# Expert down weights loaded from the scalar engine's DMA queue, in a two-layer trunk with a mixture of experts

## The chip, the cores and the metric

The kernel runs on one core of a Trainium2 chip. The metric is the device time of one execution in microseconds (us). Most executions agree within 0.3%.

## The reference

An input of 512 tokens by 1024 goes through two layers. Each layer has a mixer (eight heads of forgetting attention, four heads of retention) and then a mixture of experts, which is where the change lies. Everything is float32.

```python
def expert_block(args):
    xblk, e = args
    a = jax.nn.silu(xblk @ w_expert_gate[e]) * (xblk @ w_expert_up[e])
    return a @ w_expert_down[e]
...
out = jax.ops.segment_sum(yb * w_buf.astype(yb.dtype)[:, None], tok_buf, num_segments=N)
```

Each layer has 32 experts in 4 groups. A token takes one group and in it two experts. `w_expert_gate` and `w_expert_up` are 1024 x 512 per expert, `w_expert_down` is 512 x 1024: 2 MB each (2048 KB), 6 MB per expert, 192 MB per layer.

## The kernel before

A layer runs in two stages. In the first, the mixer, the weights are streamed as 29 slabs of 512 KB, and DMA is mostly idle. In the second, the expert stage, the kernel goes through all 32 experts in their order, with up to 64 tokens each. All the weights of all experts are read, whatever the routing.

The weights of an expert lie in one of three slots (`RING = 3`, slot e % 3), each with a part for gate, one for up and one for down. Each part has a semaphore of its own, `s_w[slot][0..2]`. Experts 0 to 2 are loaded ahead, while the mixer ends. For e from 3 on, each part of the slot is loaded as soon as TensorE has read it for expert e - 3: gate after `s_gh` (gate product done), up after `s_gu` (up product done), down after `s_yf` (down product done). SP issues these loads in `load_expert`, in that order, all into SP's one hardware queue.

What an expert does on the engines, in order:

- TensorE (`expert` in the PE block): waits for gate weights, gate product; waits for up weights, up product (both L1642); the first half of the spread of the expert before (L1618); transposes the hidden values (L1651) and the next input (L1610); waits for down weights, down product (L1658, ends with `s_yf`); the second half of the spread.
- ScalarE: silu of the gate product (L942, after `s_gh`), then, after `s_yf`, `y_hi`, the rounded weighted output (L951).
- VectorE: the gated product (L1307), copies, `y_lo`, the rest of the output (L1311, after `y_hi`), and the adds of the spread into the residual (L1326).
- GpSimd: gathers the input rows of a later expert (L702), through a DMA queue of its own (software_dynamic in the profile).

The spread of expert e needs `y_hi` and `y_lo` of e and stands one expert later on TensorE, behind the up product of e + 1. After expert 30 each engine reads whether some expert has more than 64 tokens and further blocks are needed; expert 31 comes behind that. At the end of layer 0 SP also loads the first two slabs of layer 1.

A gate or up load is cut by the shapes into 128 contiguous pieces of 16 KB (one per partition), a down load into 256 of 8 KB (two per partition). All queues are served by the same 16 DMA engines of the core.

Of the kernel before, what the change touches and what calls it, by code (L numbers as in the profile page):

```python
# [14 lines left out]
P = 128  # L15
# [7 lines left out]
NE = NG * EPG  # L23
# [18 lines left out]
RING = 3  # L42
# [231 lines left out]
def trunk_kernel(nc, x, norm_mix_w, w_in, fox_forget_b, w_out, norm_ffn_w, w_router_group, b_router_group,  # L274
                 w_router_expert, b_router_expert, w_expert_gate, w_expert_up, w_expert_down, norm_final_w,
                 const, rope, decay, number, out):
    with ExitStack() as ctx:
# [3 lines left out]
        def sem(name):  # L281
            return ctx.enter_context(nc.semaphore(name))
# [30 lines left out]
        def at(start, n, parts=P):  # L313
            return area[0:parts, start:start + n]
# [4 lines left out]
        def split(name, start, shape):  # L319
# [28 lines left out]
        wexp = [(at(s * EXPERT, 2 * KC * DE).rearrange("p (g c n) -> p g c n", g=2, c=KC),  # L348
                 at(s * EXPERT + 2 * KC * DE, (DE // P) * D).rearrange("p (c n) -> p c n", n=D))
                for s in range(RING)]  # L350
# [115 lines left out]
        s_w = [[sem(f"slot{s}_{n}_loaded") for n in ("gate", "up", "down")] for s in range(RING)]  # L466
# [6 lines left out]
        s_yf = sem("down_done")  # L473
# [33 lines left out]
        def spread_use(layer, e, t):  # L507

            return 2 * (layer * NE + e) + t // 2 + 1
# [5 lines left out]
        def _(sp):  # L515
# [5 lines left out]
            def load_slab(layer, n):  # L521

                g = layer * NU + n
                if g >= RAW:
                    sp.wait_ge(s_wlo, g - RAW + 1)
                c = COLUMN[UNITS[n]]
                if UNITS[n][0] in ("fv", "rv"):
                    r = 2 * P * UNITS[n][1]
                    sp.dma_start(slab[g % RAW].rearrange("p c n -> p (c n)").rearrange("p (c n) -> p c n", c=2),
                                 w_in[layer, r:r + 2 * P, c:c + 512].rearrange("(c p) n -> p c n", p=P)  # L530
                                 ).then_inc(s_slab[g % RAW], 16)
                else:
                    sp.dma_start(slab[g % RAW], w_in[layer, :, c:c + P].rearrange("(c p) n -> p c n", p=P)
                                 ).then_inc(s_slab[g % RAW], 16)
# [23 lines left out]
            def down_rows(layer, e):  # L558

                return w_expert_down[layer, bass.ds(e, 1), :, :].rearrange("a (b p j) n -> p (a b) (j n)", b=2, p=P)  # L560
# [11 lines left out]
            def load_down(layer, e, slot):  # L572
                sp.dma_start(wexp[slot][1].rearrange("p (b j) n -> p b (j n)", b=2), down_rows(layer, e)
                             ).then_inc(s_w[slot][2], 16)

            for layer in range(DEPTH):
                if layer == 0:
                    for n in range(RAW):
                        load_slab(layer, n)
                    sp.dma_start(tokn[:, :], number).then_inc(s_tokn, 16)  # L580
                if layer > 0:
                    sp.wait_ge(s_yf, layer * NE)
                    sp.dma_start(at(DK0, RH * T), decay).then_inc(s_decay, 16)
                    for i in range(4):
                        sp.wait_ge(s_sf[i], spread_use(layer - 1, NE - 1, NT - 1))
                    sp.dma_start(at(CS0, 2 * T), rope).then_inc(s_rope, 16)
                for n in range(RAW, NU):
                    load_slab(layer, n)
                    if layer == 0 and n == 6:
                        sp.dma_start(at(CS0, 2 * T), rope).then_inc(s_rope, 16)  # L590
                        sp.dma_start(at(DK0, RH * T), decay).then_inc(s_decay, 16)
                    if layer == 0 and n in (8, 10):
                        load_router(n // 2 - 4)
                    if layer == 0 and n in (12, 14):
                        load_norms(n // 2 - 6)
                def load_w_out(i):
                    sp.dma_start(wo[i], w_out[layer, :, 512 * i:512 * (i + 1)].rearrange("(c p) n -> p c n", p=P)
                                 ).then_inc(s_wo[i], 16)


                is_full(sp, UNITS[-1], layer)
                for half in range(2):
                    load_w_out(half)
                load_rows(layer, 0, 0, 1)

                sp.wait_ge(s_ret, RH * (layer + 1))
                load_gate_up(layer, 1, 1)
                load_down(layer, 1, 1)

                is_full(sp, ("wo", 3, 0), layer)  # L610
                load_rows(layer, 0, 0, 0)
                load_rows(layer, 2, 2, 0)


                is_full(sp, ("wo", 3, 1), layer)
                load_down(layer, 0, 0)
                load_rows(layer, 2, 2, 1)


                sp.wait_ge(s_gat[0], 16 * (layer * len(range(0, NE, 3)) + 1))  # L620
                load_down(layer, 2, 2)

                def load_expert(e, slot):

                    for i, used in enumerate((s_gh, s_gu)):
                        sp.wait_ge(used, e + (layer * NE - RING + 1))
                        load_rows(layer, e, slot, i)
                    sp.wait_ge(s_yf, e + (layer * NE - RING + 1))
                    load_down(layer, e, slot)

                for e in range(RING, NE):
                    load_expert(e, e % RING)

                sp.wait_ge(s_yf, (layer + 1) * NE - 2)
                if layer + 1 < DEPTH:
                    for n in range(RAW):
                        load_slab(layer + 1, n)
                else:
                    sp.dma_start(at(FW0, D), norm_final_w.rearrange("(a n) -> a n", a=1).broadcast_to([P, D])
                                 ).then_inc(s_fw, 16)  # L640

                sp.wait_ge(s_more, layer + 1)
                n_more = sp.value_load(ovn[0:1, 0:1], min_val=0, max_val=NOV)
                sp.wait_ge(s_yf, (layer + 1) * NE - 1)
                o = ov[layer]
                with sp.If(n_more > 0):
                    with sp.Fori(0, NOV) as j:
                        with sp.If(n_more > j):
                            ex = sp.value_load(ove[0:1, bass.ds(j, 1)], min_val=0, max_val=NE - 1)
                            sp.wait_ge(o["idx"], j + 1)  # L650
                            for i, weight in enumerate((w_expert_gate, w_expert_up)):
                                sp.dma_start(wexp[0][0][:, i, :, :].rearrange("p c n -> p (c n)"),
                                             weight[layer, bass.ds(ex, 1), :, :]
                                             .rearrange("a (p c) n -> p (a c n)", p=P)
                                             ).then_inc(o["weights"], 16)
                            sp.dma_start(wexp[0][1].rearrange("p (b j) n -> p b (j n)", b=2), down_rows(layer, ex)
                                         ).then_inc(o["weights"], 16)
# [83 lines left out]
        def _(act):  # L741
# [27 lines left out]
            for layer in range(DEPTH):  # L769
# [25 lines left out]
                for s in STEPS:  # L795
                    kind = s[0]
                    if kind == "normT":

                        c = s[1]
                        b, n = result(s, layer)  # L800
# [18 lines left out]
                    elif kind == "fq":  # L819
                        b, n = result(s, layer)  # L820
# [3 lines left out]
                    elif kind in ("fv", "rv"):  # L824
# [5 lines left out]
                        if s[1] == 3:  # L830
                            dst = fv if kind == "fv" else rv
                            for t in range(NT):
                                b, n = result(("v", kind, t), layer)
                                is_full(act, ("v", kind, t), layer)
                                nc.scalar.activation(dst[:, t, :], bank[b][:, :], ACT.Copy).then_inc(freed[b], 2)
                    elif kind in ("rq", "rk"):

                        b, n = result(s, layer)
# [9 lines left out]
                    elif kind == "rg":  # L848
                        b, n = result(s, layer)
# [11 lines left out]
                    elif kind == "S":  # L861
                        m, qb = s[1], s[2]
                        for h in (2 * m, 2 * m + 1):
                            srow += 1
                            b, n = result(("S", h, qb), layer)
# [7 lines left out]
                    elif kind == "PT":  # L873
                        h, j = s[1], s[2]
                        b, n = result(s, layer)
# [3 lines left out]
                    elif kind == "PV" and s[2] == NT - 1:  # L879
                        m = s[1]  # L880
                        b, n = result(("O", m), layer)
# [16 lines left out]
                    elif kind == "RV":  # L898

                        r = s[1]  # L900
                        b, n = result(s, layer)
# [6 lines left out]
                    elif kind == "RN":  # L908
                        r = s[1]
                        b, n = result(s, layer)  # L910
# [28 lines left out]
                def expert(e):  # L939
                    g = layer * NE + e + 1  # L940
                    act.wait_ge(s_gh, g)
                    nc.scalar.activation(sg, bank[0][:, 0:256], ACT.Silu).then_inc(s_sg, 1)  # L942
                    if e == 0:
                        act.wait_ge(s_wt, layer + 1)
                    if e == NE - 1:
                        act.preload_act_table_set("natural_log_exp_and_others")
                        if layer + 1 < DEPTH:
                            for n in range(RAW):
                                split_slab(n, layer + 1)
                    act.wait_ge(s_yf, g)  # L950
                    nc.scalar.activation(y_hi[e % 2][:, :], bank[3][:, :], ACT.Copy, scale=slot_w[:, e:e + 1]  # L951
                                         ).then_inc(s_yh, 1)

# [798 lines left out]
```

## Time and profile before

| what | value |
|---|---|
| median of 3 runs | 1557.29 us (1555.4 to 1559.31) |
| the profiled execution, its own time | 1556.86 us |
| its span, first to last instruction | 1555.0 us |
| TensorE busy | 1473.6 us, 95% |
| VectorE busy | 803.0 us, 52% |
| ScalarE busy | 336.2 us, 22% |
| read from HBM | 464.84 MB, 303 GB/s over the span |
| SP's hardware queue (q1) | 449.13 MB |
| granted TensorE clock, mean | 0.979 |

The profile is of one execution. Busy time of an engine is the time in which it had an instruction at work. A wait is idle time of an engine, put down to what came last before the next instruction. Times such as 741.99 are counted from the span's start. "To landing" is the time from a DMA's issue to its last byte's semaphore.

### The profile page before, as it was taken

Reading aid. Unit: us, or ns where it says so; the run is one execution under the profiler, and the core shown is the slowest. Engines: PE = TensorE matmul, PEld = TensorE weight load, DVE = VectorE, ACT = ScalarE, POOL = GpSimd, SP = SyncE. Lnnn points to the kernel's source line nnn. Section 1 sums busy time; section 2 is a strip of 40 time slices with the busy share of each in tenths; the row PEclk is TensorE's granted clock in tenths of the full one; section 3 lists DMA queues with packets and bytes.
Section 4 is the critical chain, followed back from the end, with each engine's and each line's share of the span. In section 5 each row is a group of like instructions: output and inputs, shape, how many; then the busy total and the mean of one; then the engine's idle time right before and its main releaser. Section 6 shows DMA issues by size and latency. Waiting matters only on the chain.

```text
span 1555.0 us, 23226 instructions
## 1 busy us (share of the span) xinstructions
PE 1473.6 (95%) x9290; PEld 931.8 (60%) x9290; DVE 803.0 (52%) x1457; ACT 336.2 (22%) x642; POOL 268.6 (17%) x156
## 2 busy tenths in 40 slices
PE   7999999799999999999799999997999999999996
PEld 5877768655555555444478777685555555554452
DVE  4047764545555555445440586635455555554446
ACT  4335562100000000000152355710000000000002
POOL 4433332100000000000134332411000000000001
PEclk9999999799999999999999999996999999999998
DMA  6432144799999999999633321448999999999994
GB/s 193 116 93 68 42 162 176 286 403 421 423 422 424 421 424 422 424 421 425 263 109 95 82 68 28 162 190 326 425 423 421 424 421 424 421 425 421 424 425 199
DMA packets 105787, 464.29 MB, mean 299 GB/s; under 512 B 16690, under 2 KB 59826, under 8 KB 72656
## 3 DMA queue, kind: packets, MB, share of 16 engines
q1 hardware_dynamic: 98064, 449.13, 72.4%
q0 software_dynamic: 6272, 12.60, 2.2%
q8 instruction: 77, 1.26, 0.3%
q10 hardware_dynamic: 1344, 1.05, 0.2%
q14 instruction: 30, 0.25, 0.0%
HBM read 464.84 MB, written 6.29 MB: 303 GB/s over the span
## 4 chain that ended last, share of the span: by engine, by line
PE 76%; DMA 17%; DVE 4%; ACT 1%; issue 1%; DVEq 0%; SPq 0%; POOLq 0%; ACTq 0%
PE bank L1642 23%; DMA area<-in_w_expert_up_dram 16%; PE bank L1658 11%; PE bank L1618 7%; PE bank L1493 5%; PE bank L1495 5%; PE bank L1494 5%; PE bank L1560 2%; PE bank L1562 2%; PE bank L1561 2%; PE bank L1478 2%; PE bank L1477 2%; PE bank L1476 2%; PE bank L1510 2%; DVE area L1334 1%
## 5 line engine op out<-in xcount | busy, mean ns | idle before, releaser
L1642 PE MATMUL bank<-area 128*64 128x256 f32 x4096 | 465.6, 385 | 19.2 <-DMA area<-in_w_expert_up_dram 16.7
L1642 PEld LDWEIGHTS bank<-area 128*64 128x64 f32 x4096 | 290.4, 138 | 190.0 <-issue 29.4
L1326 DVE TENSOR_TENSOR xres<-xres,bank 128x512 f32<-128x512 f32 x512 | 316.7, 681 | 3.0 <-PE bank L1618 3.0
L1658 PE MATMUL bank<-area 128*64 128x512 f32 x1024 | 233.8, 599 | 6.8 <-DVE area L1334 2.1
L702 POOL DMA_INDIRECT area<-rows,gath x64 | 71.9, 1124 | 746.9 <-PE bank L1610 714.3
L676 POOL TENSOR_TENSOR w_lo<-area,w_hi 128x1024 fp32r<-128x1024 f32 x58 | 142.7, 2461 | 295.0 <-ACT w_hi L775 295.0
L1307 DVE TENSOR_TENSOR area<-area,bank 128x256 f32<-128x256 f32 x64 | 27.0, 422 | 303.6 <-PE bank L1642 303.6
L951 ACT ACTIVATE y_hi<-bank,slot_w 128x512 fp32r<-128x512 f32 x64 | 44.0, 688 | 579.7 <-PE bank L1658 579.7
L1658 PEld LDWEIGHTS bank<-area 128*64 128x64 f32 x1024 | 67.8, 136 | 131.7 <-issue 109.6
L1493 PE MATMUL bank<-h_hi,w_hi 128*128 128x512 f32 x336 | 135.1, 402 | 2.2 <-DVE h_lo L1153 2.1
L1495 PE MATMUL bank<-h_hi,w_lo 128*128 128x512 f32 x336 | 131.1, 390 | 0.0
L1494 PE MATMUL bank<-h_lo,w_hi 128*128 128x512 f32 x336 | 131.0, 390 | 0.0
L1618 PE MATMUL bank<-y_hi,onehot 64*128 64x512 f32 x512 | 115.8, 445 | 10.9 <-DVE xres L1326 6.2
L1618 PE MATMUL bank<-y_lo,onehot 64*128 64x512 f32 x512 | 102.6, 393 | 0.0
L1618 PEld LDWEIGHTS bank<-y_hi,onehot 64*128 64x128 f32 x512 | 48.3, 184 | 90.4 <-issue 78.7
L942 ACT ACTIVATE area<-bank 128x256 f32<-128x256 f32 x64 | 24.6, 384 | 289.8 <-PE bank L1642 289.8
L1311 DVE SCALAR_TENSOR_TENSOR y_lo<-bank,slot_w,y_hi 128x512 fp32r<-128x512 f32 x64 | 48.1, 751 | 71.1 <-ACT y_hi L951 71.1
L1493 PEld LDWEIGHTS bank<-h_hi,w_hi 128*128 128x128 f32 x336 | 63.0, 187 | 26.1 <-issue 10.3
L775 ACT ACTIVATE w_hi<-area 128x1024 fp32r<-128x1024 f32 x58 | 61.3, 1058 | 69.2 <-PE bank L1478 39.1
L1495 PEld LDWEIGHTS bank<-h_hi,w_lo 128*128 128x128 f32 x336 | 63.1, 188 | 13.7
L1494 PEld LDWEIGHTS bank<-h_lo,w_hi 128*128 128x128 f32 x336 | 63.1, 188 | 11.9
L1334 DVE COPY area<-bank 128x256 f32<-128x256 f32 x64 | 27.2, 425 | 68.2 <-PE bank L1651 68.2
(174 smaller groups left out, 1617.1 us busy)
## 6 DMA issues: line engine op xcount, KB each, us to landing
area<-in_w_expert_up_dram SPq DMA_DIRECT2D x64, 2048.0 KB, 27.3
area<-in_w_expert_gate_dram SPq DMA_DIRECT2D x64, 2048.0 KB, 25.8
area<-in_w_expert_down_dram SPq DMA_DIRECT2D x64, 2048.0 KB, 26.6
area<-in_w_in_dram SPq DMA_DIRECT2D x58, 512.0 KB, 3.9
area<-in_w_out_dram SPq DMA_DIRECT2D x4, 2048.0 KB, 10.6
rows<-area POOLq DMA_DIRECT2D x8, 512.0 KB, 6.6
area<-in_decay_dram SPq DMA_DIRECT2D x2, 1024.0 KB, 5.8
out_dram<-area SPq DMA_DIRECT2D x4, 512.0 KB, 2.9
```

The lines of the kernel that those rows point to most:

```text
L676: nc.gpsimd.tensor_tensor(w_lo[g % CUT][:, :, :], slab[g % RAW], w_hi[g % CUT][:, :, :].bitcast(F32), ALU.subtract).then_inc(s_wlo, 1)
L702: pool.indirect_dma_start(out=xg[e % 3], out_offset=None, in_=rows_dram, in_offset=bass.IndirectOffsetOnAxis(ap=gath[:, e:e + 1], axis=0), ...
L775: nc.scalar.activation(w_hi[g % CUT][:, :, :], slab[g % RAW], ACT.Copy).then_inc(s_whi, 1)
L951: nc.scalar.activation(y_hi[e % 2][:, :], bank[3][:, :], ACT.Copy, scale=slot_w[:, e:e + 1]).then_inc(s_yh, 1)
L1311: return nc.vector.scalar_tensor_tensor(out=y_lo[e % 2][:, :], in0=bank[3][:, :], scalar=weight, in1=y_hi[e % 2][:, :].bitcast(F32), op0=A ...
L1326: tt(xs, xs, bank[4 + i][:, :], ALU.add).then_inc(s_sa[i], 1)
L1493: mm(o[:, :], hi[:, c, :], h_hi[:, c, :], start=(c == 0), stop=False)
L1494: mm(o[:, :], hi[:, c, :], h_lo[:, c, :], start=False, stop=False)
L1495: last = mm(o[:, :], lo[:, c, :], h_hi[:, c, :], start=False, stop=(c == KC - 1))
L1618: yield mm(bank[4 + 2 * (t % 2) + half][:, :], onehot[parity][rows, P * t:P * (t + 1)], part[rows, :], start=(w_ == 0), stop=(w_ == 1))
L1642: last = mm(bank[i][SLOTS * half:SLOTS * (half + 1), 0:256], xT[:, c % 4, c // 4, :], w[:, i, c, 256 * half:256 * (half + 1)], start=(c == ...
L1658: last = mm(bank[3][SLOTS * half:SLOTS * (half + 1), :], hx[:, c % 2, c // 2, :], w[:, c, 512 * half:512 * (half + 1)], start=(c == 0), st ...
```

## The change

The down loads for experts 3 to 31 leave SP's `load_expert`. ScalarE issues them instead: in its own `expert`, after its wait for the down product of expert e, it issues the down load of expert e + 3 into its own hardware queue (q10 in the profile), and then computes `y_hi` of expert e as before. The gate and up loads, and the down loads of experts 0 to 2, stay on SP.

```diff
@@ -625,8 +625,6 @@
                     for i, used in enumerate((s_gh, s_gu)):
                         sp.wait_ge(used, e + (layer * NE - RING + 1))
                         load_rows(layer, e, slot, i)
-                    sp.wait_ge(s_yf, e + (layer * NE - RING + 1))
-                    load_down(layer, e, slot)
 
                 for e in range(RING, NE):
                     load_expert(e, e % RING)
@@ -948,6 +946,11 @@
                             for n in range(RAW):
                                 split_slab(n, layer + 1)
                     act.wait_ge(s_yf, g)
+                    if e + RING < NE:
+                        slot = e % RING
+                        act.dma_start(wexp[slot][1].rearrange("p (b j) n -> p b (j n)", b=2),
+                                      w_expert_down[layer, e + RING, :, :].rearrange("(b p j) n -> p b (j n)", b=2, p=P)
+                                      ).then_inc(s_w[slot][2], 16)
                     nc.scalar.activation(y_hi[e % 2][:, :], bank[3][:, :], ACT.Copy, scale=slot_w[:, e:e + 1]
                                          ).then_inc(s_yh, 1)
 
```

How SP's program stands before, from the last down load ahead of the stage (down 2) to the gate load of expert 5; down_done is `s_yf`:

```order
L573 DMA area<-in_w_expert_down_dram 128x2x2048 [waits rows_gathered0]
L565 DMA area<-in_w_expert_gate_dram 128x4096 [waits expert_gate_done]
L565 DMA area<-in_w_expert_up_dram 128x4096 [waits gate_up_done]
L573 DMA area<-in_w_expert_down_dram 128x2x2048 [waits down_done]
L565 DMA area<-in_w_expert_gate_dram 128x4096 [waits expert_gate_done]
L565 DMA area<-in_w_expert_up_dram 128x4096 [waits gate_up_done]
L573 DMA area<-in_w_expert_down_dram 128x2x2048 [waits down_done]
L565 DMA area<-in_w_expert_gate_dram 128x4096 [waits expert_gate_done]
```

And in the changed kernel, from the same down 2:

```order
L573 DMA area<-in_w_expert_down_dram 128x2x2048 [waits rows_gathered0]
L565 DMA area<-in_w_expert_gate_dram 128x4096 [waits expert_gate_done]
L565 DMA area<-in_w_expert_up_dram 128x4096 [waits gate_up_done]
L565 DMA area<-in_w_expert_gate_dram 128x4096 [waits expert_gate_done]
L565 DMA area<-in_w_expert_up_dram 128x4096 [waits gate_up_done]
```

The down loads and their wait are gone from SP, and gates and ups follow each other directly.

ScalarE's program before, at the start of the expert stage (experts 0 to 2, silu and y_hi in turn):

```order
L942 ACTIVATE area<-bank 128x256 [waits expert_gate_done,tables_ready]
L951 ACTIVATE y_hi_64<-bank,slot_w 128x512 [waits down_done,slot_weights_ready]
L942 ACTIVATE area<-bank 128x256 [waits expert_gate_done]
L951 ACTIVATE y_hi_65<-bank,slot_w 128x512 [waits down_done]
L942 ACTIVATE area<-bank 128x256 [waits expert_gate_done]
```

And in the changed kernel, at the same place (line numbers are two lower for what stands above the new lines):

```order
L940 ACTIVATE area<-bank 128x256 [waits expert_gate_done,tables_ready]
L951 DMA area<-in_w_expert_down_dram 128x2x2048 [waits down_done,slot_weights_ready]
L954 ACTIVATE y_hi_64<-bank,slot_w 128x512
L940 ACTIVATE area<-bank 128x256 [waits expert_gate_done]
L951 DMA area<-in_w_expert_down_dram 128x2x2048 [waits down_done]
L954 ACTIVATE y_hi_65<-bank,slot_w 128x512
L940 ACTIVATE area<-bank 128x256 [waits expert_gate_done]
```

The wait for the down product moves from y_hi to the new DMA, and y_hi follows the DMA on ScalarE.

## Rows read from the trace of the kernel before

**Rows 1.** The page: busy us, GB/s in 40 slices, packets, queues' packets and MB.

```profile
PE 1473.6 (95%) x9290; PEld 931.8 (60%) x9290; DVE 803.0 (52%) x1457; ACT 336.2 (22%) x642; POOL 268.6 (17%) x156
...
GB/s 193 116 93 68 42 162 176 286 403 421 423 422 424 421 424 422 424 421 425 263 109 95 82 68 28 162 190 326 425 423 421 424 421 424 421 425 421 424 425 199
DMA packets 105787, 464.29 MB, mean 299 GB/s; under 512 B 16690, under 2 KB 59826, under 8 KB 72656
...
q10 hardware_dynamic: 1344, 1.05, 0.2%
```

**Rows 2.** Timeline 505 to 530: start us, us, engine, line, [idle before <-releaser].

```profile
506.33 7.13 PE L1642 MATMUL bank<-area 128*64 128x256 f32 x64
...
519.17 0.38 SPq L573 DMA_DIRECT2D area<-in_w_expert_down_dram  x1
519.18 0.69 ACT L951 ACTIVATE y_hi<-bank,slot_w 128x512 fp32r<-128x512 f32 x1 [8.75 <-PE bank L1658]
...
519.90 0.75 DVE L1311 SCALAR_TENSOR_TENSOR y_lo<-bank,slot_w,y_hi 128x512 fp32r<-128x512 f32 x1 [0.99 <-ACT y_hi L951]
...
520.19 7.13 PE L1642 MATMUL bank<-area 128*64 128x256 f32 x64
...
527.25 0.50 PE L1618 MATMUL bank<-y_hi,onehot 64*128 64x512 f32 x2
...
527.43 0.42 DVE L1307 TENSOR_TENSOR area<-area,bank 128x256 f32<-128x256 f32 x1 [4.39 <-PE bank L1642]
```

**Rows 3.** Waits of PE, 625 to 760, then 1400 to 1525: us, times, longest.

```profile
PE bank L1642 <- DMA area<-in_w_expert_up_dram: 8.6, 8, 1.5
...
PE bank L1642 <- DMA area<-in_w_expert_up_dram: 8.1, 8, 1.2
```

**Rows 4.** Timeline of PE at expert 30 of layer 0, then of layer 1.

```profile
741.99 3.67 PE L1642 MATMUL bank<-area 128*64 128x256 f32 x32 [1.11 <-DMA area<-in_w_expert_up_dram]
...
747.67 0.65 PE L1658 MATMUL bank<-area 128*64 128x512 f32 x2 [0.52 <-DVE area L1334]
...
1513.01 3.67 PE L1642 MATMUL bank<-area 128*64 128x256 f32 x32 [0.68 <-DMA area<-in_w_expert_up_dram]
...
1518.69 1.51 PE L1658 MATMUL bank<-area 128*64 128x512 f32 x6 [0.52 <-DVE area L1334]
```

**Rows 5.** Line L573, down 31 of each layer: issue ns, start us, landing us.

```profile
L573 SPq DMA_DIRECT2D area<-in_w_expert_down_dram x1: 3692/3692/3692, 721.2 to 721.2; - x1
...
DMA to landing us min/median/max: 40.7/40.7/40.7
...
L573 SPq DMA_DIRECT2D area<-in_w_expert_down_dram x1: 4259/4259/4259, 1491.8 to 1491.8; - x1
...
DMA to landing us min/median/max: 41.1/41.1/41.1
```

**Rows 6.** Timeline 0 to 3: ScalarE issues two loads of the input.

```profile
0.73 0.90 ACTq L763 DMA_DIRECT2D xres<-in_x_dram  x2
```

**Rows 7.** The page's DMA issues: count, KB each, median us to landing.

```profile
area<-in_w_expert_down_dram SPq DMA_DIRECT2D x64, 2048.0 KB, 26.6
...
area<-rows,gath POOLq DMA_INDIRECT x64, 8.2
```

**Rows 8.** DMA queues, 2.5 to 4.5, then 5.5 to 6.5: packets, MB, share.

```profile
q10 hardware_dynamic: 85, 0.35, 46.6%
q1 hardware_dynamic: 90, 0.37, 46.3%
...
q10 hardware_dynamic: 60, 0.25, 59.9%
q1 hardware_dynamic: 61, 0.17, 42.7%
```

**Rows 9.** Timeline of SP 312 to 342: down 3, gate 4 and down 4 are issued.

```profile
323.63 0.38 SPq L573 DMA_DIRECT2D area<-in_w_expert_down_dram  x1
327.08 0.33 SPq L565 DMA_DIRECT2D area<-in_w_expert_gate_dram  x1
...
337.19 0.38 SPq L573 DMA_DIRECT2D area<-in_w_expert_down_dram  x1
```

## The prediction

> **What bounds the kernel now.** I read the page first, then the waits of TensorE, then one expert in order of time, then the last experts of each layer and the DMA issues. On the page the reader is to see two plateaus in the GB/s row, 421 to 425, one for each layer's expert stage, beside a TensorE that is busy 95% of the span [rows 1]. So in those stages two resources are nearly full at once, and the question is which one is late last.
>
> One expert of TensorE in mid-stage takes 520.19 - 506.33 = 13.86 us from gate to gate, and it waits for nothing [rows 2]. One expert's weights are three loads of 2.097 MB, 6.29 MB, which at 424 GB/s take 14.8 us. The transfers are thus the slower stream by about 1 us per expert; a ring of three slots gives TensorE a lead, which it spends during the layer. Its waits show the end of that: all 16 waits for up weights, 8.6 us and 8.1 us, lie at the end of the two layers, after 625 and after 1400 us [rows 3]. Expert 30 is the last that waits: in layer 0 its up product starts at 741.99, when the load lands, and its down product at 747.67; in layer 1 these are 1513.01 and 1518.69 [rows 4]. From up to down it is 5.7 us both times. After expert 30 the kernel looks whether there are further blocks, adds old results, and starts expert 31, whose weights come early enough. So the stage ends a fixed time after expert 30's weights, and what counts is when these land, measured back from the stage's last byte.
>
> That last byte is down 31 now. It lands at 721.2 + 40.7 = 761.9 in layer 0 and 1491.8 + 41.1 = 1532.9 in layer 1 [rows 5]. Down 30 starts 14.2 us before it in both layers (761.9 - 747.67, 1532.9 - 1518.69). The single queue explains this: behind up 30 lie down 30, gate 31, up 31, down 31, four loads in 19.9 us (761.9 - 741.99), and 19.9 - 5.7 = 14.2.
>
> **What the change does.** It removes 29 down loads per layer from SP and issues the same 29 from ScalarE, at the same semaphore. Bytes, packets and the moment at which each is asked for stay: SP issues a down load at 519.17 and ScalarE starts y_hi, behind the same wait, at 519.18 [rows 2]. SP waited in program order for things that also happen in this order, so SP's gate and up loads don't come earlier in time either. Three costs remain.
>
> 1. *ScalarE's issue.* Two loads issued from ScalarE at the start took 0.90 us, 0.45 each [rows 6]. Queued behind it on ScalarE is y_hi, behind that VectorE's y_lo, then VectorE's adds, then TensorE's spread. y_lo ends at 520.65 and the spread that reads it starts at 527.25, 6.6 us later; VectorE is idle 4.39 us before it needs to be ready again at 527.43 [rows 2]. So 0.45 us costs 0, and up to 4.4 us would be hidden. Without that cover it would be 58 x 0.45 = 26 us. SP's issues late in the stage take longer, 3.69 and 4.26 us, because its queue is full then: 40.7 us to landing is some eight loads of 5 us [rows 5]. ScalarE's queue will hold three down loads at most, one for each slot, and even 4.3 us would stay under 4.4. I take 0.
>
> 2. *The total rate.* The engines that move the data are the same 16, full already at 424 GB/s [rows 1], so T, the time of the stage's last byte, stays. Bounds: a gain up to what the waits and the slower pace hold now (rival D), a loss of 0. I take 0.
>
> 3. *The order in which loads land.* This is the term. Today a down load stands behind all earlier gates and ups. From a queue of its own it does not: transfers in another queue now, the row gathers, land in 8.2 us where the down loads need 26.6 [rows 7]. How two queues share is to be seen at the start of the program, where SP and ScalarE both load: from 2.5 to 4.5 us the queues move 90 and 85 packets; from 5.5 to 6.5 us 61 and 60 packets, though one moves 0.17 MB and the other 0.25 MB [rows 8]. They take turns packet by packet, whatever the packet's size. The shapes in the code give 128 pieces of 16 KB for a gate or up load and 256 of 8 KB for a down load, 32,768 in all (the page counts 105,787 - 72,656 = 33,131 packets of 8 KB and over [rows 1]); per engine that is 8 + 8 packets of gate and up, and 16 of down, per expert. At 424 / 16 = 26.5 GB/s they take 0.62 and 0.31 us, one turn of both 0.93. While both queues are backed up, an expert's down load takes 16 x 0.93 = 14.9 us, and so do its gate and up. New ones are asked for every 13.86 us, so both queues stay backed up and run in lockstep to the end of the layer, with the offset of the start.
>
> The offset: down 3 is asked for at 323.63, gate 4 at 327.08 [rows 9], 3.45 us or 3.7 turns later. So gate 4 is at most 4 packets behind down 3, and down e ends when up e+1 has k = 4 of its 8 packets done. The tail of up 3 still in SP's queue shifts this, and down 4 is asked for 13.56 us after down 3 [rows 9], less than 14.9, but if ScalarE's queue runs dry for a moment, k falls. So k is between 0 and 4; I take 2, the middle.
>
> Now the end. When down 30's last packet is done, an engine still has 8 - k packets of up 31 and 16 of down 31: with k = 2, 6 x 0.62 + 16 x 0.31 = 8.7 us before T. TensorE has had up 30 for (8 + k) x 0.93 = 9.3 us by then and needs 5.7, so the down load is what it waits for. Down 30 starts 8.7 us before T where it was 14.2: 5.5 us later per layer (4.2 with k = 0, 6.7 with k = 4). Everything behind it, expert 31, the next layer, the final rows, shifts by that.
>
> **Sum.** 2 x 5.5 = 11 us, with bounds of 8.4 and 13.4 from the offset. The profiled execution has a span of 1555.0 and a time of 1556.9; its span becomes 1566. On the median of the runs shown, 1557.3, that is 1568.3.
>
> The Trainium skill, page "DMA: Bandwidth & Descriptors", section "Queues, rings and completion order", says that an engine goes round its queues by whole packets of about 9 to 17 descriptors. By that rule a turn would be about one load's share of an engine, load against load, and the queues would halve the rate: rival B. The near-equal counts in short stretches at the start [rows 8] speak for turns of single packets instead; those were of 4 KB and less, and no row shows it for 8 and 16 KB.
>
> **Rivals.**
>
> *B, the down loads get half of the rate or more.* If turns are by bytes, or load by load, a down load takes 2 x 5.0 = 10 us, under 13.86, and ScalarE's queue is always nearly empty. Then all down loads are in when up 30 lands, and behind it lie only gate 31 and up 31, 9.9 us instead of 19.9: 10 us later per layer, +20, 1577. For it: large packets could be cut differently from small ones. Against it: the unequal bytes in [rows 8].
>
> *C, no change that can be told.* If the engines took the packets of both queues in the order of asking, the time stays 1557. The best offset comes near that: if six packets of down 30 remain when up 30 ends, down 30 follows 6 x 0.93 = 5.6 us later, just in time, and up 30 ends 9.9 + 22 x 0.31 = 16.7 us before T instead of 19.9, 3.2 us later per layer, 1564. Against it: the gathers' 8.2 us [rows 7].
>
> *D, faster.* A second queue could lift the rate, if today's single queue leaves gaps between loads. 32 experts are 201 MB, 475 us at 424 GB/s; 1.2% more, 429 GB/s, would repay the 5.5 us, and anything above that makes the kernel faster. At most it takes TensorE back to 13.86 us per expert: in the last 8 experts that is 8 x (14.8 - 13.86) plus what the gathers add, some 8 to 10 us per layer, 1538. Against it: the plateau holds at 421 to 425 with or without gathers in another queue beside it [rows 1].
> The same page of the Trainium skill, in its "Rules for kernel authors", says that spreading loads over issuing engines gives no bandwidth, only issue time; the GB/s plateau agrees, though no run here has two such queues under it.
>
> *E, ScalarE is held in its issue* for more than 4.4 us by a full queue, as SP is at the end. y_hi and the spread would then be late at every expert. A 6 us issue in the last ten experts would cost 1.6 us each where TensorE isn't waiting for weights anyway, so 1570 to 1580.
>
> **Chances.** A, my forecast, 0.62 (within it 0.02 that it falls under 0.3%); B 0.15; C 0.13, of which 0.03, the best offset, lie above 0.3%; D 0.07; E 0.03. A measurement of this kernel can tell about 0.3%, 4.7 us, from no change. Faster is D but for its small gains, 0.06; same is 0.10 of C, 0.02 of A and 0.01 of D, 0.13; slower is the rest, 0.81. A's own range is 1564 to 1573 with the offset's bounds and the runs' spread of 2 us. Taking in C's centre below and the middle of B above gives 1555 to 1579, which leaves out most of D, and the upper parts of B and E.
>
> **What would show it.** In the trace of the changed kernel: the queue that moves 1.05 MB now (q10 [rows 1]) moves about 122 MB more; the waits for up weights at the end of both layers are gone or small, and the down product waits for down weights instead, some 1.2 us at each of the last ten experts or so; the waits for weights together grow by about 11 us; GB/s stays at 421 to 425; down 30 starts some 5.5 us later in layer 0 and 11 in layer 1; down loads take longer to land than up loads in mid-stage. If the down loads land in about 12 us and TensorE waits for up weights, B is right. If GB/s exceeds 429, D is. What would make me wrong: turns that aren't by packet at these sizes, or an offset outside 0 to 4.

## The result and the profile after

The changed kernel takes 1573.82 us (median of 4 runs, 1570.81 to 1576.57) against 1557.86 for the kernel before on the same chip: a ratio of 1.0103, interval 1.0086 to 1.012, so 13.4 to 18.7 us more. It is slower, as forecast, and inside the range; the forecast of 11 us was short by about a third. It lies just above the 1564 to 1573 that the forecast's own mechanism allowed, and is inside only because the range took in rival B up to its middle. The profiled execution has a span of 1569.0 us, 14.0 more than before.

The page of the changed kernel: GB/s in 40 slices, then the queues' packets, MB and share, then the DMA issues with KB each and us to landing.

```profile
GB/s 192 119 87 67 41 161 176 310 403 421 423 423 424 423 423 422 425 422 424 190 108 94 81 68 28 168 198 360 423 423 422 423 422 423 423 423 422 423 423 105
...
q1 hardware_dynamic: 82288, 327.49, 53.1%
q10 hardware_dynamic: 17120, 122.69, 18.8%
...
area<-in_w_expert_up_dram SPq DMA_DIRECT2D x64, 2048.0 KB, 32.1
area<-in_w_expert_gate_dram SPq DMA_DIRECT2D x64, 2048.0 KB, 27.8
area<-in_w_expert_down_dram ACTq DMA_DIRECT2D x58, 2048.0 KB, 26.5
```

The plateau is the same, 421 to 425 [rows 1]: a second queue moves nothing faster. The 122 MB are on q10. Up loads now land 5 us later than before (27.3 before), down loads as before (26.6, [rows 7]).

The waits of TensorE for weights in the changed kernel (us, times, longest), over the span and then for 640 to 770:

```profile
PE bank L1645 <- DMA area<-in_w_expert_up_dram: 30.3, 20, 3.0
...
PE bank L1645 <- DMA area<-in_w_expert_up_dram: 11.8, 8, 2.3
```

They are waits for up weights still, 30.3 us instead of 8.6 + 8.1 [rows 3]; there is none for down weights. So the place where I expected the loss is wrong. The end of each layer shows the loss itself, TensorE at experts 30 of layer 0 and of layer 1 in the timeline:

```profile
751.56 3.67 PE L1645 MATMUL bank<-area 128*64 128x256 f32 x32 [2.33 <-DMA area<-in_w_expert_up_dram]
...
757.25 3.65 PE L1661 MATMUL bank<-area 128*64 128x512 f32 x16 [0.52 <-DVE area L1337]
...
1523.52 7.13 PE L1645 MATMUL bank<-area 128*64 128x256 f32 x64
...
1532.65 0.65 PE L1661 MATMUL bank<-area 128*64 128x512 f32 x2 [0.52 <-DVE area L1337]
```

Down 30 starts 9.6 us later in layer 0 and 14.0 later in layer 1 (747.67 and 1518.69 before [rows 4]). When do its loads land, against the stage's last byte? Line L565 of the changed kernel, up 30 and then up 31 of layer 0, the issue's start and the us to landing:

```profile
L565 SPq DMA_DIRECT2D area<-in_w_expert_up_dram x1: 327/327/327, 708.3 to 708.3; - x1
...
DMA to landing us min/median/max: 43.2/43.2/43.2
...
L565 SPq DMA_DIRECT2D area<-in_w_expert_up_dram x1: 328/328/328, 724.0 to 724.0; - x1
...
DMA to landing us min/median/max: 38.3/38.3/38.3
```

Up 31 is the last to land now, at 762.3, where down 31 was before at 761.9 [rows 5]: the stage's last byte has not moved. But up 30 lands at 751.5, 10.8 us ahead of it, where it was 19.9. Behind up 30 lie only gate 31 and up 31, and the last few pieces of down 31: from 751.5 to 763 ScalarE's queue (q10) moves 0.05 MB, six pieces of 8 KB and six small packets.

```profile
q1 hardware_dynamic: 1442, 3.54, 78.8%
q10 hardware_dynamic: 12, 0.05, 1.0%
```

In layer 1 up 30 lands 11.3 us ahead (1526.4 and 1537.7). There expert 30 itself does not wait: the last wait is expert 29's, 2.02 us at 1511, whose up product then takes 5.36 us instead of 3.67 (last section), so TensorE comes to up 30 just after it has landed. That is the end state of rival B, though not by its mechanism, as the next rows show.

The changed kernel's DMA in mid-stage, 420 to 540, both queues backed up: all packets with the small ones, then packets, MB and share of the two queues.

```profile
DMA packets 5182, 50.72 MB, mean 423 GB/s; under 512 B 841, under 2 KB 841, under 8 KB 1101
...
q1 hardware_dynamic: 2225, 32.31, 63.8%
q10 hardware_dynamic: 2227, 17.20, 34.3%
```

The queues move the same number of packets to within 0.1%, at 8 and 16 KB as they did at 4 KB and less [rows 8]; they don't share bytes. Equal counts alone leave open whether a turn is one packet or some fixed number. The trace's packet records settle it: between 420 and 540, wherever just one packet ends and just one starts within 5 ns, and both are of these two queues, the second is of the other queue, 1550 times of 1550. So a turn is one packet.

The mean packet, though, is 14.52 KB (32.31 / 2225) and 7.72 KB, not 16.38 and 8.19. With one packet for the semaphore write of each load these come out: 16 x 16.384 / 18 = 14.56 for gate and up, 16 x 8.192 / 17 = 7.71 for down. (Data pieces alone, 32.31 MB by 16.384 KB and 17.20 MB by 8.192 KB, would be 1972 and 2100, which are not equal.) Per expert and engine SP's queue needs 16 + 2 = 18 turns, ScalarE's 16 + 1 = 17. I had counted 16 and 16. The down loads gain one turn per expert and creep ahead. The landings show it, an up load and the down load asked for 5 to 6 us after it, at expert 3 and at expert 18:

```profile
L565 SPq DMA_DIRECT2D area<-in_w_expert_up_dram x1: 328/328/328, 318.7 to 318.7; - x1
...
DMA to landing us min/median/max: 11.1/11.1/11.1
...
L951 ACTq DMA_DIRECT2D area<-in_w_expert_down_dram x1: 402/402/402, 324.0 to 324.0; - x1
...
DMA to landing us min/median/max: 15.9/15.9/15.9
```

```profile
L565 SPq DMA_DIRECT2D area<-in_w_expert_up_dram x1: 328/328/328, 527.7 to 527.7; - x1
...
DMA to landing us min/median/max: 36.0/36.0/36.0
...
L951 ACTq DMA_DIRECT2D area<-in_w_expert_down_dram x1: 374/374/374, 533.4 to 533.4; - x1
...
DMA to landing us min/median/max: 29.8/29.8/29.8
```

At expert 3 the down load lands 10.1 us behind the up load (339.9 and 329.8), at expert 18 it lands 0.5 us ahead (563.2 and 563.7), and down 30, asked for at 713.9 and landing 26.1 us later, is 11.5 us ahead of up 30 (740.0 and 751.5). That is 21.6 us in 27 experts, 0.8 us each.

### The profile page after: what moved, and what is told of

It is laid out like the page before. It is cut to its first block, busy times and chain, and to the rows that moved or that the text cites. A ratio compares the mean times of both kernels' runs of the same rounds, so it can differ in the third digit from the quotient of the medians.

```text
span 1569.0 us, 23226 instructions
## 1 busy us (share of the span) xinstructions
PE 1476.0 (94%) x9290; PEld 930.7 (59%) x9290; DVE 802.4 (51%) x1457; ACT 336.4 (21%) x642; POOL 268.9 (17%) x156
## 4 chain that ended last, share of the span: by engine, by line
PE 70%; DMA 24%; DVE 3%; ACT 2%; issue 1%; DVEq 0%; SPq 0%; POOLq 0%; ACTq 0%
DMA area<-in_w_expert_up_dram 21%; PE bank L1645 20%; PE bank L1661 9%; PE bank L1621 6%; PE bank L1496 5%; PE bank L1498 5%; PE bank L1497 5%; PE bank L1563 2%; PE bank L1565 2%; PE bank L1564 2%; PE bank L1481 2%; PE bank L1479 2%; PE bank L1480 2%; PE bank L1513 2%; DMA rows<-area 1%
## 5 line engine op out<-in xcount | busy, mean ns | idle before, releaser
L1645 PE MATMUL bank<-area 128*64 128x256 f32 x4096 | 469.6, 386 | 31.8 <-DMA area<-in_w_expert_up_dram 30.3
L1496 PEld LDWEIGHTS bank<-h_hi,w_hi 128*128 128x128 f32 x336 | 63.0, 187 | 26.1 <-issue 10.3
## 6 DMA issues: line engine op xcount, KB each, us to landing
area<-in_w_expert_up_dram SPq DMA_DIRECT2D x64, 2048.0 KB, 32.1
area<-in_w_expert_down_dram ACTq DMA_DIRECT2D x58, 2048.0 KB, 26.5
```

The costliest lines, as they stand in the source:

```text
L1496: mm(o[:, :], hi[:, c, :], h_hi[:, c, :], start=(c == 0), stop=False)
L1645: last = mm(bank[i][SLOTS * half:SLOTS * (half + 1), 0:256], xT[:, c % 4, c // 4, :], w[:, i, c, 256 * half:256 * (half + 1)], start=(c == ...
```

## The experiments

Eight kernels were run, each compared with the kernel before on the same chip. Together the first four put three theories against each other: that only the order of landing counts and the order follows from turns; that ScalarE's issue ahead of y_hi costs; that two queues cost something all through the stage.

**One turn more for the down loads.** Each down load becomes two of 1 MB with the same pieces, on both queues; TensorE waits for twice the count. (The same change in SP's `load_down` is left out of the diff.)

```diff
-                        act.dma_start(wexp[slot][1].rearrange("p (b j) n -> p b (j n)", b=2),
-                                      w_expert_down[layer, e + RING, :, :].rearrange("(b p j) n -> p b (j n)", b=2, p=P)
-                                      ).then_inc(s_w[slot][2], 16)
+                        for b in range(2):
+                            act.dma_start(wexp[slot][1][:, 2 * b:2 * b + 2, :].rearrange("p j n -> p (j n)"),
+                                          w_expert_down[layer, e + RING, 256 * b:256 * (b + 1), :]
+                                          .rearrange("(p j) n -> p (j n)", p=P)).then_inc(s_w[slot][2], 16)
...
-                    pe.wait_ge(s_w[i][2], loads)
+                    pe.wait_ge(s_w[i][2], 2 * loads)
```

> Every down load becomes two loads of 1 MB with the same 8 KB pieces. Turn theory (the DMA engines take turns packet by packet, and each load's semaphore write is a packet too, so per expert and engine SP's queue has 16 + 2 = 18 turns and ScalarE's 16 + 1 = 17, and the down loads creep ahead): now it is 18 against 18, the offset of the start stays, down loads land after up loads to the end, TensorE waits for down weights and not for up weights, and the time is that of the recorded sum, 8 to 14 us over the kernel before, 1566 to 1572. Rival, ScalarE's queue is favoured or shares by bytes: cutting loads in two changes nothing, waits for up weights stay, 1574. Rival, the issue in front of y_hi costs: two issues cost twice, over 1580.

Measured: 1569.15 us, ratio 1.007 [1.0057, 1.0083] to a kernel before of 1558.19, 8.9 to 12.9 us more. In its profile, the wait for weights over the span:

```profile
PE bank L1664 <- DMA area<-in_w_expert_down_dram: 33.6, 23, 2.4
```

And its packets from 420 to 540, then its queues' packets, MB, share:

```profile
DMA packets 5275, 50.73 MB, mean 423 GB/s; under 512 B 974, under 2 KB 974, under 8 KB 1234
...
q1 hardware_dynamic: 2273, 33.01, 65.0%
q10 hardware_dynamic: 2273, 16.52, 33.1%
```

The same bytes in the same pieces, and one more semaphore write per load turns the picture over: all waits are for down weights, none for up. The packets are equal again, those under 512 B rise from 841 to 974, and q10's mean packet is 7.27 KB (16 x 8.192 / 18 = 7.28). The recorded forecast's chain holds here, and its size: 11 us. Down 30 of layer 0 starts at 754.25, after a wait for its weights, 8.7 us before the stage's last byte (down 31's, asked for at 727.9 and landing 35.1 us later, 763.0), as the forecast had it:

```profile
754.25 5.35 PE L1664 MATMUL bank<-area 128*64 128x512 f32 x16 [2.28 <-DMA area<-in_w_expert_down_dram]
```

The rivals fall: a favoured queue or a share by bytes would not answer to the number of semaphore writes, and the kernel with two issues on ScalarE is faster than the one with one.

**The last six on SP.** Down loads of experts 26 to 31 go back to SP's queue.

```diff
-                    if e + RING < NE:
+                    if e + RING < NE - 6:
                         slot = e % RING
...
+                    if e >= NE - 6:
+                        sp.wait_ge(s_yf, e + (layer * NE - RING + 1))
+                        load_down(layer, e, slot)
```

> Down loads of experts 3 to 25 on ScalarE's queue, those of 26 to 31 on SP in the old place. Theory that only the order at the end of each layer counts: behind up 30 lie down 30, gate 31, up 31, down 31 again, about 20 us, and the time is that of the kernel before within 3 us, 1555 to 1561. Rival, two queues cost something throughout the stage: 23 of 29 loads still pay, about 1570.

Measured: 1558.24 us, ratio 0.9998 [0.9986, 1.001]. 23 of the 29 down loads per layer go through ScalarE and cost nothing; the six at the end cost everything. Its weight waits are 17.1 us in all, about those of the kernel before, though seen earlier: 6.9 us of layer 0's lie before expert 26. What is lost in mid-stage is lead, and TensorE gets it back when the order is put right, since the last byte comes when it does.

**The order alone, on one queue.** The kernel before, with down ahead of gate and up from expert 16 on.

```diff
+                    if e >= NE // 2:
+                        sp.wait_ge(s_yf, e + (layer * NE - RING + 1))
+                        load_down(layer, e, slot)
                     for i, used in enumerate((s_gh, s_gu)):
                         sp.wait_ge(used, e + (layer * NE - RING + 1))
                         load_rows(layer, e, slot, i)
-                    sp.wait_ge(s_yf, e + (layer * NE - RING + 1))
-                    load_down(layer, e, slot)
+                    if e < NE // 2:
+                        sp.wait_ge(s_yf, e + (layer * NE - RING + 1))
+                        load_down(layer, e, slot)
```

> The kernel before with one queue, but from expert 16 on SP issues down, gate, up instead of gate, up, down. Theory that the landing order alone costs: behind up 30 lie down 31, gate 31 and up 31, 15 us instead of 20, so expert 30 is 5 us later per layer, 10 us in all, 1565 to 1571, with waits for up weights and no second queue. Rival, it is the second queue or ScalarE's issuing that costs: 1558.

Measured: 1568.76 us, ratio 1.0061 [1.0048, 1.0074], 7.5 to 11.5 us more, without ScalarE or a second queue. In its timeline, up 30 of layer 0:

```profile
749.51 3.67 PE L1646 MATMUL bank<-area 128*64 128x256 f32 x32 [1.07 <-DMA area<-in_w_expert_up_dram]
```

And the landing, min/median/max, of gate 31 and up 31, of which up 31, asked for at 729.5, is the longer:

```profile
DMA to landing us min/median/max: 30.3/32.5/34.7
```

Up 31 lands at 729.5 + 34.7 = 764.2, so up 30 stands 14.7 us ahead of the last byte: the three loads of the expectation, where the kernel before has four.

**The issue behind y_hi.** The changed kernel with two statements exchanged.

```diff
                     act.wait_ge(s_yf, g)
+                    nc.scalar.activation(y_hi[e % 2][:, :], bank[3][:, :], ACT.Copy, scale=slot_w[:, e:e + 1]
+                                         ).then_inc(s_yh, 1)
                     if e + RING < NE:
...
-                    nc.scalar.activation(y_hi[e % 2][:, :], bank[3][:, :], ACT.Copy, scale=slot_w[:, e:e + 1]
-                                         ).then_inc(s_yh, 1)
```

> The changed kernel with the DMA issued behind y_hi instead of ahead of it. Turn and order theory: the issue ahead of y_hi is hidden, so nothing changes, 1571 to 1577. Rival, y_hi late by the issue is what costs: back to 1558.

Measured: 1573.86 us, ratio 1.0096 [1.0079, 1.0112]: the changed kernel's time. The issue is hidden. In the changed kernel's own timeline:

```profile
547.25 0.38 ACTq L951 DMA_DIRECT2D area<-in_w_expert_down_dram  x1
...
547.67 0.69 ACT L954 ACTIVATE y_hi<-bank,slot_w 128x512 fp32r<-128x512 f32 x1 [9.15 <-PE bank L1661]
...
548.39 0.75 DVE L1314 SCALAR_TENSOR_TENSOR y_lo<-bank,slot_w,y_hi 128x512 fp32r<-128x512 f32 x1 [1.42 <-ACT y_hi L954]
...
555.50 0.42 DVE L1310 TENSOR_TENSOR area<-area,bank 128x256 f32<-128x256 f32 x1 [3.98 <-PE bank L1645]
```

The issue takes 0.38 us, y_hi starts 0.42 us after it, and VectorE's idle time before the next product goes from 4.39 [rows 2] to 3.98 us. No issue of the 58 takes more than 0.40 us, so rival E is out.

**Other sizes of piece.** If turns are by packet, the size of a piece sets the share. Down loads were cut into 128 pieces of 16 KB and into 512 of 4 KB, each on ScalarE's queue and, as its twin, on SP's. The rows of the down weights then stand in other partitions, so the hidden columns are taken in another order; the sums are the same. Only the main lines of the two on ScalarE's queue are shown; SP's loads are cut in the same way.

```diff
# 16 KB
...
-                                      w_expert_down[layer, e + RING, :, :].rearrange("(b p j) n -> p b (j n)", b=2, p=P)
+                                      w_expert_down[layer, e + RING, :, :].rearrange("(p j) n -> p (j n)", p=P)
...
-                                          xT[:, c % 4, c // 4, :], w[:, i, c, 256 * half:256 * (half + 1)],
+                                          xT[:, c % 4, c // 4, :],
+                                          w[:, i, c, :].rearrange("p (q h j) -> p h q j", h=2, j=2)[:, half, :, :],
...
# 4 KB
...
-                                      w_expert_down[layer, e + RING, :, :].rearrange("(b p j) n -> p b (j n)", b=2, p=P)
+                                      w_expert_down[layer, e + RING, :, :].rearrange("(c p) n -> p c n", p=P)
...
-                    return tt(hh.rearrange("p (j q) -> p j q", j=2), sg.rearrange("p (q j) -> p j q", j=2),
-                              bank[1][:, 0:256].rearrange("p (q j) -> p j q", j=2), ALU.mult)
+                    return tt(hh, sg, bank[1][:, 0:256], ALU.mult)
```

> The changed kernel with down loads in 128 pieces of 16 KB instead of 256 of 8 KB (which hidden columns go to which half of the rows is changed to fit; the sums are the same). Turn theory: a down load is now 8 + 1 = 9 turns per engine, each as long as a gate or up turn, about 9 x 1.24 = 11 us, less than 13.86 us per expert, so ScalarE's queue does not back up: down loads land some 12 to 14 us after they are asked for all through the stage, nothing but gate 31 and up 31 lies behind up 30, and the time is about 20 us over its twin on SP's queue, waits for up weights. Rival, the share goes by bytes whatever the pieces: landing near 26 us as in the changed kernel, 16 us over.

> The twin of the last on one queue: the kernel before with down loads in 16 KB pieces. Order theory: same order, same bytes, so within 0.3% of the kernel before, 1553 to 1561; a gain of 1 to 4 us if larger pieces save something on each packet.

> The changed kernel with down loads in 512 pieces of 4 KB (the hidden columns in another order to fit; the sums are the same). Turn theory: 32 + 1 = 33 turns for a down load against 18 for gate and up, so now gate and up creep ahead: down loads take longer to land than up loads by 10 us and more, TensorE waits for down weights from early in the stage, and with only down 31 behind down 30 the kernel is at least 18 us over its twin on SP's queue, up to 45 if the waits come in bursts. Rival, the share goes by bytes: the same as the changed kernel, 16 us over, with waits for up weights.

> The twin of the last on one queue: the kernel before with down loads in 4 KB pieces. Order theory: within 0.5% of the kernel before, 1555 to 1565, the upper part if smaller pieces cost something on each packet.

| pieces | on ScalarE's queue | on SP's queue | difference |
|---|---|---|---|
| 16 KB | 1574.69 (1.0108 [1.0088, 1.0127]) | 1557.76 (0.9997 [0.9987, 1.0007]) | 16.9 us |
| 8 KB (the result's runs) | 1573.82 (1.0103 [1.0086, 1.012]) | 1557.86 | 16.0 us |
| 4 KB | 1603.54 (1.0286 [1.0263, 1.0308]) | 1566.02 (1.005 [1.0034, 1.0065]) | 37.5 us |

From the pages of the two on ScalarE's queue, the DMA issues with KB and us to landing, with 16 KB and then with 4 KB pieces, and last the wait for weights with 4 KB:

```profile
area<-in_w_expert_up_dram SPq DMA_DIRECT2D x64, 2048.0 KB, 30.4
...
area<-in_w_expert_down_dram ACTq DMA_DIRECT2D x58, 2048.0 KB, 15.0
```

```profile
area<-in_w_expert_up_dram SPq DMA_DIRECT2D x64, 2048.0 KB, 14.8
area<-in_w_expert_gate_dram SPq DMA_DIRECT2D x64, 2048.0 KB, 11.0
area<-in_w_expert_down_dram ACTq DMA_DIRECT2D x58, 2048.0 KB, 36.9
```

```profile
PE bank L1660 <- DMA area<-in_w_expert_down_dram: 54.0, 15, 8.5
```

With 9 turns the down loads land in 15.0 us (I had expected 12 to 14) and do not back up; with 33 turns they take 36.9 while up takes 14.8, and TensorE waits 54 us for down weights, in bursts of up to 8.5. In both one queue runs dry at times, so the counts are no longer equal: from 420 to 540 SP's queue moves 2202 packets and ScalarE's 1234 with 16 KB, 2236 and 4202 with 4 KB. A share by bytes would have given three equal rows.

I had expected some 20 us for 16 KB: the difference is 16.9. Its twin isn't a clean measure, since the gate and up products that read every other pair of columns take 7.47 us instead of 7.13, an expert 14.2 instead of 13.86, and TensorE no longer waits for weights at all in it. So in the twin down 30 starts at 748.59 and 1519.54, 12.6 us before the last byte (761.2 and 1532.1) instead of 14.2. That is 1.6 us less to lose per layer, 3.2 in all, an estimate from these rows that covers the missing 3 us. The 4 KB twin is 1 us over what I gave it: its plateau is 415 to 423 GB/s instead of 421 to 425.

## Why the prediction was right, and where not

- *What bounds the stage.* Right. The last byte stays (761.9 before, 762.3 after), TensorE stands at weights at the end, and the loss is set by what lies behind expert 30's loads. The last six on SP and the order on one queue show it.
- *ScalarE's issue costs nothing.* Right, by the exchange of issue and y_hi: 1573.86 against 1573.82.
- *The total rate stays.* Right, 421 to 425 GB/s; rival D is out. The Trainium skill's rule that spreading loads over issuing engines gives no bandwidth (page "DMA: Bandwidth & Descriptors", section "Rules for kernel authors") agrees with this.
- *The queues take turns packet by packet.* Right, 2225 to 2227 packets, and the queue changes from each packet to the next. The same page of the Trainium skill speaks of whole packets of about 9 to 17 descriptors per turn (section "Queues, rings and completion order"). What the profile counts as packets here does not fit that, and the measurement decides: by turns of a load's share the queues would have moved 17 packets of a down load to 9 of a gate or up load.
- *Sixteen turns against sixteen, "in lockstep to the end of the layer, with the offset of the start".* This step failed. Each load's semaphore write takes a turn of its own, so it is 18 against 17. The down loads gain one turn, some 0.8 us, at each expert, and by the end k is far below 0 instead of 2. An offset outside 0 to 4 was among the signs of being wrong.
- *TensorE waits for down weights, and down loads take longer to land than up loads.* Wrong as a consequence: it waits for up weights, and down loads land in 26.5 us against 32.1. With 18 against 18 it does wait for down, and costs the 11 us that I had summed.
- *The size.* The term of 5.5 us per layer was too small. Up 30 lands 10.8 and 11.3 us before the last byte instead of 19.9, so 9.1 and 8.6 us per layer, about 17.7 in all; the median rose by 16.0, the profiled span by 14.0. That the time still fell inside the range is luck: only the range's upper part, which stood for rival B, holds it. (The term's own bounds come out as 4.3 and 6.8 from its terms, not 4.2 and 6.7.) Of the 9.6 us by which down 30 is late in layer 0, 5.7 are left when layer 1's experts start (1079.18 before, 1084.88 after). Most of what is won back lies between down 30 and expert 31: its gate product starts 10.56 us after down 30 before (758.23 - 747.67), 8.44 after (765.69 - 757.25), and takes 8.27 us before, 7.13 after. Before, TensorE stood idle there for 1.15, 0.46 and 1.44 us, the last with no releaser in the profile, and from 757.2 to 760.6 its granted clock was at the lower of its two levels, 1.2 GHz. In the changed kernel the idle time of 1.44 us is missing and the clock stays at 2.4 GHz. Why TensorE stood idle for 1.44 us is not shown.

TensorE before, with the clock (0.50, behind the five engines' times) in 757.2 to 760.6, and then in the changed kernel, with the clock (1.00) in 757 to 766:

```profile
757.29 0.58 PE L1618 MATMUL bank<-y_hi,onehot 64*128 64x512 f32 x1 [1.44 <-issue]
...
758.23 8.27 PE L1642 MATMUL bank<-area 128*64 128x256 f32 x64
...
757.20:760.60 3.40, 3.31 (x15) 1.72 (x16) 1.28 (x2) 0.00 (x0) 0.00 (x0) 0.50 0.89 320
...
765.69 7.13 PE L1645 MATMUL bank<-area 128*64 128x256 f32 x64
...
757.00:766.00 9.00, 7.15 (x40) 3.13 (x42) 7.30 (x14) 0.69 (x1) 0.00 (x0) 1.00 0.49 174
```

## What to carry to other kernels

When the transfers are saturated, a second queue changed no rate here (421 to 425 GB/s either way) but reordered what lands, and its worth is read from what still lies behind the last load that someone waits for. Two backed-up queues alternated packet by packet, so the piece size and the number of loads, each with a semaphore write, set the shares; count those, not the bytes. If loads must go through a second queue, put the last few of a stage back in the first.

## What was not expected of the hardware

- A load's semaphore write takes a turn between queues like an 8 or 16 KB piece: cutting each down load in two, same bytes and pieces, moved all of TensorE's weight waits from up (30.3 us) to down (33.6 us).
- In the changed kernel, some waits of 2 to 3 us for weights are followed by a stretch at 1.2 GHz, others (2.33 us at expert 30 of layer 0) are not. After 2.02 us at 1511 the up product takes 5.36 us instead of 3.67, and the granted clock is 0.50, the lower level, from 1511.9 to 1515.4:

```profile
1511.43 5.36 PE L1645 MATMUL bank<-area 128*64 128x256 f32 x32 [2.02 <-DMA area<-in_w_expert_up_dram]
```

- Small pieces cost rate: on one queue, down loads in 4 KB pieces hold 415 to 423 GB/s and 1566.0 us, in 8 KB 421 to 425 and 1557.9, in 16 KB 424 to 426 and 1557.8 (with the slower products).
